# First loads of an eight-core decoder kernel in another order: ten staging places, second weight chunk behind the scale chunks, third to fifth without a gate

## What was changed

Staging gets ten places for the first 16 modulation chunks (four in x's fourth tile, two in the fourth, two in the second and two in the third tile of `xn`). The second weight chunk is issued once the seventh modulation chunk has landed, before: once the first tile of x has. The third to fifth are issued once the fourteenth modulation chunk has landed; before, the third was issued behind the eighth chunk, and the fourth and fifth behind GpSimd's first gate. The sixth moves from behind gate 1 to behind gate 0, the last two from gate 2 to gate 1. The normalizations that write the second and third tile of `xn` wait for the reductions that read the staging there.

```diff
--- before.py
+++ after.py
@@ -15,9 +15,11 @@
 TT = 512
 NTT = S // TT
 EPS = 1e-6
-STAGES = [i % 6 for i in range(30)] + [(6, 7, 4, 5)[i % 4] for i in range(22)] + [8, 9, 6, 7] + [8, 9] * 4
-NSTG = 10
+AHEAD = (0, 1, 2, 3, 4, 5, 8, 9, 10, 11)
+STAGES = [AHEAD[i % 10] for i in range(16)] + [i % 6 for i in range(16, 30)] + [(6, 7, 4, 5)[i % 4] for i in range(22)] + [8, 9, 6, 7] + [8, 9] * 4
+NSTG = 12
 LAST_IN = {b: max(i for i in range(64) if STAGES[i] == b) for b in range(NSTG)}
+AHEAD_IN = {tt: max(i for i in range(16) if STAGES[i] in bs) for tt, bs in ((1, (8, 9)), (2, (10, 11)))}
 XIN_AFTER = max(i for i in range(30) if STAGES[i] < 4) + 1
 RING = 4096
 ARENA = 52336
@@ -38,7 +40,7 @@
 NORMS = [(0, 0), (1, 0), (2, 0), (3, 0), (0, 1), (1, 1), (2, 1), (3, 1)]
 SQUARES = {1: 3, 2: 11, 3: 18, 4: 22, 5: 25, 6: 29}
 
-LOADS = {0: (3, 4), 1: (5,), 2: (6, 7)}
+LOADS = {0: (5,), 1: (6, 7)}
 WO_LOAD = 6
 NORMALIZE = {6: 1, 14: 2, 21: 3}
 POOL_NORMALIZE = {25: (4, 0, 3), 26: (4, 3, 6), 27: (4, 6, 8), 28: (5, 0, 3), 29: (5, 3, 6), 30: (5, 6, 8)}
@@ -362,7 +364,7 @@
             b = buf_of(i)
             if b < 4:
                 return xT[:, 2 * b:2 * b + 2, 3 * TT:]
-            tt, b = (3, 0, 1)[(b - 4) // 2], b % 2
+            tt, b = (3, 0, 1, 2)[(b - 4) // 2], b % 2
             return xn[:, tt, 4 * b:4 * (b + 1), :].rearrange("p a b -> p (a b)").bitcast(F32).rearrange("p (a b) -> p a b", a=2)
 
         def WOB(k):
@@ -448,11 +450,12 @@
                     e.dma_start(out=dst[:, 4 * h:4 * h + 4, :], in_=src[j, :, 4 * h:4 * h + 4, :]).then_inc(sem_w, 16)
 
             load(wA_d, 0, WCH(0), s_w[0])
-            w.wait_ge(s_x[0], 16)
+            w.wait_ge(s_m[buf_of(6)], 16 * nth_of[6])
             load(wA_d, 1, WCH(1), s_w[1])
 
-            w.wait_ge(s_m[buf_of(7)], 16 * nth_of[7])
-            load(wA_d, 2, WCH(2), s_w[2])
+            w.wait_ge(s_m[buf_of(13)], 16 * nth_of[13])
+            for j in (2, 3, 4):
+                load(wA_d, j, WCH(j), s_w[j])
             for k in range(32):
                 if 14 <= k < 18:
 
@@ -530,7 +533,7 @@
                     x_in(2)
                 if freed_at(i) > 0:
                     w.wait_ge(s_red, freed_at(i))
-                elif buf_of(i) >= 6:
+                if i >= 30 and buf_of(i) >= 6:
                     w.wait_ge(s_g[3], 8 if buf_of(i) < 8 else 16)
                 e.dma_start(out=stage(i), in_=modT_d[CHUNKS[i]].rearrange("p (a b) -> p a b", a=2)).then_inc(s_m[buf_of(i)], 16)
             for s in range(-5, n + 2):
@@ -1030,8 +1033,7 @@
                     if adds:
                         add_a(OUTS[k][0], adds.pop(0))
                     if norm:
-                        if NORMALIZE[k] == 3:
-                            w.wait_ge(s_red, 1 + LAST_IN[5])
+                        w.wait_ge(s_red, 1 + (LAST_IN[5] if NORMALIZE[k] == 3 else AHEAD_IN[NORMALIZE[k]]))
                         normalize_a(NORMALIZE[k], norm[:3])
                         del norm[:3]
                     reduce_mod((more + 1) // 2 if last else more // 2)
```

## The computation

```python
def modulation(c, w, b, n):
    m = jax.nn.silu(c) @ w + b
    return jnp.split(m, n, axis=-1)

def modulated_norm(x, g, shift, scale):
    return rmsnorm(x, g) * (1.0 + scale[:, None, :]) + shift[:, None, :]

def short_conv_layer(x, c, mod_w, mod_b, norm_g, w_in, conv_w, w_out):
    shift, scale, gate = modulation(c, mod_w, mod_b, 3)
    h = modulated_norm(x, norm_g, shift, scale)
    proj = h @ w_in
    b_gate, c_gate, u, z = jnp.split(proj, 4, axis=-1)
    y = b_gate * causal_dwconv(c_gate * u, conv_w)
    y = y * jax.nn.silu(z)
    return x + gate[:, None, :] * (y @ w_out)
...
# then: k, v from modulated_norm(x, ...) @ w_kv; stick-breaking attention of 16 heads,
# gated by silu(z), projected by w_out, added to x; final rmsnorm
```

## The kernel as it stood

| what | before |
|---|---|
| median of 3 executions | 1115.55 us (1114.4 to 1115.76) |
| profiled execution: time, span of the slowest core | 1115.09 us, 1113.6 us |
| busy over the span | TensorE 85%, VectorE 82%, ScalarE 70%, GpSimd 9% |
| queue of SyncE (hardware_dynamic) | 48.83 MB, 14.3% of the engines' time |
| queue of GpSimd (software_dynamic, converting) | 23.07 MB, 12.4% |
| one modulation chunk, one half of a weight chunk | 512 KB each as landed |

### Its profile

One profiled execution on the slowest core, in us unless ns is written; L12 is line 12 of the kernel. 1 busy time (PEld: TensorE's weight loads), 2 busy tenths in 40 slices (PEclk: granted clock), 3 DMA queues, 4 the chain that ended last, 5 costly groups with the idle time before them and its releaser, 6 DMA issues.

```text
span 1113.6 us, 19177 instructions; the slowest of 8 cores (1109.8 to 1113.6 us)
## 1 busy us (share of the span) xinstructions
PE 948.4 (85%) x6012; PEld 408.9 (37%) x6112; DVE 910.3 (82%) x1532; ACT 779.1 (70%) x935; POOL 99.5 (9%) x111
## 2 busy tenths in 40 slices
PE   0379999999998978878989989889989999888886
PEld 0035444444444434323433434334334344332222
DVE  0563778989848457999999999999999999978886
ACT  0225435336455237999999999999999999976793
POOL 0022311211345010000000000000000000000000
PEclk9989999999999989989999999999999999999998
DMA  8989883772340012020011020020020020102104
GB/s 208 221 192 168 176 262 100 211 199 83 96 77 1 1 20 39 1 39 1 2 15 24 2 39 2 1 39 1 2 39 2 1 39 1 20 1 77 53 25 151
DMA packets 26978, 73.13 MB, mean 66 GB/s; under 512 B 2176, under 2 KB 2176, under 8 KB 26880
## 3 DMA queue, kind: packets, MB, share of 16 engines
q1 hardware_dynamic: 19392, 48.83, 14.3%
q0 software_dynamic: 7488, 23.07, 12.4%
HBM read 84.47 MB, written 8.39 MB: 83 GB/s over the span
## 4 chain that ended last, share of the span: by engine, by line
PE 54%; ACT 14%; issue 12%; DVE 12%; DMA 5%; SPq 1%; DVEq 0%; ACTq 0%
PE ps L661 14%; PE ps L623 9%; PE ps L568 5%; PE ps L702 4%; PE ps L711 4%; ACT scratch_sb L883 4%; PE ps L574 4%; DMA xT_sb<-modT 4%; ACT scratch_sb L868 4%; PE ps L729 4%; PE ps L690 3%; PE ps L632 3%; PE ps L735 2%; ACT scratch_sb L873 2%; DVE wch_sb L962 1%
## 5 line engine op out<-in xcount | busy, mean ns | idle before, releaser
L883 ACT ACTIVATE scratch_sb<-ps 128x2048 bf16<-128x2048 f32 (+1 forms) x160 | 275.0, 1719 | 37.6 <-PE ps L735 19.5
L623 PE MATMUL ps<-xn_sb,wch_sb 128*128 128x512 bf16 x753 | 180.6, 381 | 25.4 <-DVE scratch_sb L986 9.6
L1112 DVE TENSOR_TENSOR scratch_sb<-scratch_sb 128x2048 bf16<-128x2048 bf16 (+1 forms) x160 | 177.5, 1110 | 4.0 <-ACT scratch_sb L868 3.7
L661 PE MATMUL ps<-xn_sb,scratch_sb 128*128 128x512 bf16 x746 | 171.9, 379 | 1.2
L868 ACT ACTIVATE scratch_sb<-ps 128x1024 bf16<-128x1024 f32 (+1 forms) x160 | 152.1, 950 | 17.7 <-PE ps L711 16.9
L873 ACT ACTIVATE scratch_sb<-scratch_sb 128x1024 bf16<-128x1024 bf16 (+1 forms) x160 | 158.2, 989 | 0.0
L1096 DVE TENSOR_SCALAR scratch_sb<-scratch_sb 128x2048 bf16<-128x2048 bf16 (+1 forms) x160 | 101.3, 633 | 29.2 <-ACT scratch_sb L883 28.5
L623 PEld LDWEIGHTS ps<-xn_sb,wch_sb 128*128 128x128 bf16 x768 | 73.1, 98 | 118.1 <-issue 38.6
L729 PE MATMUL ps<-scratch_sb 64*128 64x512 bf16 (+1 forms) x640 | 91.4, 363 | 20.7 <-ACT scratch_sb L883 20.7
L661 PEld LDWEIGHTS ps<-xn_sb,scratch_sb 128*128 128x128 bf16 x768 | 74.5, 98 | 88.4 <-issue 0.2
L1118 DVE TENSOR_TENSOR scratch_sb<-scratch_sb 128x1024 bf16<-128x1024 bf16 (+1 forms) x160 | 100.5, 628 | 0.3
(11 more groups left out here) (92 smaller groups left out, 1162.6 us busy)
## 6 DMA issues: line engine op xcount, KB each, us to landing
xn_sb<-modT SPq DMA_DIRECT2D x44, 512.0 KB, 5.3
xT_sb<-modT SPq DMA_DIRECT2D x20, 512.0 KB, 14.1
wch_sb<-wB POOLq DMA_DIRECT2D x16, 512.0 KB, 7.8
xT_sb<-xT SPq DMA_DIRECT2D x3, 2048.0 KB, 18.9
scratch_sb<-wA POOLq DMA_DIRECT2D x12, 512.0 KB, 13.8
outT<-xT_sb SPq DMA_DIRECT2D x3, 2048.0 KB, 7.2
wch_sb<-wA POOLq DMA_DIRECT2D x4, 512.0 KB, 12.4
xT_sb<-xT POOLq DMA_DIRECT2D x4, 512.0 KB, 6.2
```

What stands on the lines that cost most here:

```text
L623: m = e.matmul(bank(t), lhsT=wch[:, buf, kc, g * 128:(g + 1) * 128], rhs=xn[:, t.tt, kc, :], start=(kc == 0), stop=(kc == 7))
L661: i = e.matmul(ps[:, (4 * k + gi) % 6, :], lhsT=WCH(j)[:, kc, g * 128:(g + 1) * 128], rhs=xn[:, tt, kc, :], start=(kc == 0), stop=(kc == 7))
L883: e.activation(out=Xb[:, u % NX, :, :, c0:TT].rearrange("p a b c -> p (a b) c"), in_=ps[:, 0:4, c0:TT], func=AF.Exp, scale=0.125).then_inc ...
L1112: e.tensor_tensor(out=Xs, in0=Xs, in1=Pb[:, s % 2, None, :, c0s:TT].to_broadcast([128, 2, 2, TT - c0s]), op=ALU.mult).then_inc(s_A, 1)
```

## Expected

The prediction took the order of transferred bytes to bound the start, with TensorE and the attention's own chain bounding the rest. The shift vector's 6.5 us gain lasts to the end: 1115.5 - 6.5 = 1109 us, range 1105 to 1113.

## On the chip

Change in run time: +0.16%.

| | before | after |
|---|---|---|
| median of 20 executions each | 1116.7 us | 1118.6 us |
| ratio, 95% interval | | 1.0016 [1.0008, 1.0023] |
| profiled execution, span of the slowest core | 1113.6 us | 1116.3 us |
| TensorE busy | 85% | 86% |

The kernel became about 1.8 us slower, which is small but outside its interval.

A forecast was written before the change was run, and what follows sets the result against it.

The forecast's parts named there:

- What bounds the start: Before TensorE's first projection and first bias product: claimed waits for scale and shift vectors, set by the order of transferred bytes.
- The first step: Second weight chunk no longer among scale chunks four to eight: eighth reduction near 41 us, first projection near 44, 7 us earlier.
- The second step: Third weight chunk leaves behind shift chunk six of eight, second travels here instead: shift vector 6.5 us earlier, near 62 us.
- The third step: After the first bias product: weight chunks three to five follow in time, engines work through after 70 us, no new wait.
- the rival: Released weight halves and second x tile delay shift chunks and each other; TensorE starves, end near 1118 us; slower given 0.06.
- TensorE idling as before between: Between first projection and first bias product: TensorE's idling stays as before the change, where 6.92 us went on the shift vector.
- The strongest way to the other side: Shift chunks delayed by released halves and x tile, TensorE starves at each of four chunks, end near 1118 us; slower 0.06.
- Neither tied to absolute time: Behind the start: convolution bound by TensorE, attention by its own chain, so the 6.5 us gained last to the end.

## Afterwards

### Why the prediction was wrong

**The main cause of the measured outcome** is one wait that the change itself made. The first projection comes 7.2 us earlier and the first bias product, which needs the shift vector, 8.2 us, but this lead is used up before the fourth weight chunk is needed (the head of step 3; the first four steps, counted from 0, use the first four chunks in turn). The third weight chunk lands too late: it is whole at 78.1 us, where TensorE asks for it at 72.5 us. Behind the wait the granted clock is 0.50 for most of step 2. The condition for the late chunk is the second 2 MB tile of x, which the change lets out at 42.7 us, ahead of the chunk (56.6 us), instead of at 58.4. Shown: with this tile held until the third chunk had landed, the wait is gone on all cores and the lead at step 3 is 7.1 us in the mean over the cores. (The kernel as a whole then took 1132.3 us, because the held tile came 22 us late for ScalarE.) With the tile left early and the fourth to eighth weight chunk put back behind their gates, the wait shrinks from a mean of 4.8 to 1.9 us and the kernel takes 1112.2 us, 0.31% less than before the change (0.9969 [0.9958, 0.998]).

**What bounds the start: right.** The prediction said that TensorE waits first for the scale and then for the shift vector, both bound by transfers. Moving transfers moved both, and the first reduction, ahead of which nothing was moved, stayed at 31.4 us.

**The first step, "the first projection near 44 us, 7 us earlier": right.** It was 43.79 us, and the eighth reduction was at 40.9 us for the 41 that were expected. No run separates the two parts of the change that act here, the ten places and the second weight chunk behind the scale chunks.

**The second step, "the shift vector 6.5 us earlier, near 62 us": right in kind, 1.7 us too small.** The first bias product came at 60.84 us instead of 69.00. The runs add what carried it. With the third weight chunk left where it was before, behind the eighth modulation chunk, the first bias product came at 67.5 us in the mean instead of 61.1. That kernel took 1116.1 us (ratio 0.9994 [0.9978, 1.001]), and 1115.6 us (0.9991 [0.9979, 1.0002]) with the fourth to eighth chunk behind their gates as well. So the lead of the first projection counts for little alone; it is the removal of the third chunk from among the shift chunks that brings the shift vector forward.

**The third step, "I expect no new wait": this one failed.** The prediction said that weight chunks three to five must follow in time, and judged that by the sum of transfers. A wait of 4.8 us in the mean over the cores came before step 2. Three things were wrong with that step.

- The x tile was left out of the order; only the rival names it. Before the change SyncE came to it only at 58.43 us, as the last places had to be freed; ten places freed its issue too, to 42.66 us, ahead of the third weight chunk at 56.6. None of the changed lines touches that issue. Its transfer took 45.2 us instead of 15.5, and with the tile issued behind the third chunk again, that chunk was whole at 70.0 us. The page "DMA: Bandwidth & Descriptors" of the Trainium skill (section "Queues, rings and completion order") states that each transfer engine takes turns between the queues it has work for. The trace agrees so far as it goes: in 60 to 66 us both moved data, the converting queue of the weights 0.80 MB and the plain one of the x tile 0.20 MB.
- A transfer is done when its last part is. Of the x tile's 16 landing signals twelve had come by 63.9 us and the last at 87.8; of the third chunk's 32, 28 had come by 71.1 us and the last at 78.1. With the fourth to eighth chunk behind their gates the transfer engines were 0.56 busy in 66 to 72 us while the third chunk was still under way. An average share near 1 says when the mean engine is done, not the last. The page "DMA: Bandwidth & Descriptors" of the Trainium skill (section "Why a DMA increments its semaphore by 16 and not by 1") states that the engines of a transfer finish independently and only the full count means that all has landed; these signals, spread over 29 us for one tile, agree.
- Issuing the fourth and fifth chunk with the third, and the last three one gate earlier, was not neutral while the x tile went ahead. It cost 5.2 us, the difference of the ratios 1.0016 and 0.9969. With the x tile behind the third chunk, that chunk was in time either way. How transfers issued later slow an earlier one on the engines that lag is not shown.

**"TensorE idling as before between" left the clock out.** Behind the wait before step 2, with TensorE busy for 0.54 us of 72 to 78 us, the granted clock was 0.50 in 78 to 84 us, and step 2 took 10.6 us from head to head instead of 7.7. So the 5.9 us of waiting cost 8.7.

**The strongest way to the other side was named, and it is nearly the one that came.** It gave 1118 us by starved steps; the measured time is 1118.6, above the range of 1105 to 1113 us, and by the ratio just inside the 0.2% to which a chance of 0.11 was given, with 0.06 for more. It expected late shift chunks and then starving at four weight chunks. The shift chunks came 8 us early, and on six of eight cores TensorE starved at one chunk, with the slow clock behind it, on the other two at two. That its number fits so closely is luck.

**"Neither tied to absolute time": right to about 200 us, and not quite behind it.** The prediction took it that what is won at the start lasts to the end. From the head of step 4 (near 95 us) to 199 us every core keeps its lead or lag against the kernel before to 0.1 us. Between 199 and 251 us five of the eight cores of the changed kernel then fall back by 1.5 to 1.7 us against the kernel before. They are the ones whose granted clock averages 0.88 in 210 to 224 us where it was 1.00 before; core 5 before and after:

```profile
210.00:224.00 14.00, 11.64 (x55) 5.13 (x54) 13.83 (x22) 2.97 (x6) 2.48 (x3) 1.00 0.91 272
210.00:224.00 14.00, 11.64 (x47) 4.80 (x46) 13.15 (x22) 3.43 (x8) 2.86 (x3) 0.88 0.94 292
```

Before, two cores have such a stretch, after, seven. With the fourth to eighth chunk behind their gates the lead of 4.0 us at step 3 (83.2 against 87.2 us in the mean) is 3.1 us at the end of the same profiled execution; over all ten executions the mean core ended 4.8 us earlier (1107.2 against 1112.0 us).

**What stays open.** At step 3 the changed kernel is level with the one before, in the mean over the cores (87.0 and 87.2 us) and on its latest core (88.97 and 88.83), and it is still level at 199 us. So the lost lead explains why nothing was won, and the 1.8 us come behind it: in the profiled execution the mean core is 1.0 us later at 251 us, all of it on the cores with the stretch of low clock just told, and 1.2 us later at the end. The spread between cores is the smaller part, as the mean core too ends later over the executions that the ratio counts (1113.4 us, against 1112.0 and 1112.7 in two sets of the kernel before). Why the clock falls on more cores near 216 us is not shown, and each kernel has one profiled execution. Whether an x tile in smaller pieces would remove the remaining wait was not tried.

### What to carry to other kernels

When an order of loads is changed, list every transfer that the same issuing engine makes behind them. Freeing places for one sort frees the issue of the next, and it may then stand in front of what is wanted first. For each consumer, compare the landing of the last part with the time at which it is needed after the gain, not before it: a slack of some microseconds is used up by the very lead that the change brings. Release a transfer early only when something needs it early; a gate that seems to hold back a load can be what keeps the load in front of it short.

### What the runs showed of the hardware

- The landing signals of one transfer can lie far apart. The 2 MB x tile, issued at 42.7 us, had twelve of its 16 signals by 63.9 us and the last four at 71.3, 79.5, 87.2 and 87.8 us; every core shows such a tail of four. Issued at 58.4 us, before the change, it had all 16 within 4.6 us.
- Weight chunks of one queue, issued 1 us apart, became whole in the order of their issue (78.1, 85.1, 91.8 us), but 26 of the fourth chunk's 32 signals came before the last one of the third.
- The same 2 MB tile took 15.5 us from issue to landing where little ran beside it, and 32.6, 40.5, 45.0 and 45.2 us beside or ahead of converting weight transfers.
- Holding a transfer back did not shorten it: the x tile issued 18.5 us later than in the changed kernel (61.2 instead of 42.7 us) landed 18.4 us later, at 106.2 us, and the kernel took 1129 us (ratio 1.0095 instead of 1.0016).
- A wait of 5.9 us cost another 2.9 us in the step behind it, at a granted clock of 0.50.
- A stretch of the lower clock near 216 us, with TensorE at work before and behind it, cost a core 1.5 to 1.7 us.
